# A hybrid Mamba and attention layer on eight cores: the step size dt multiplies the decay blocks instead of x, and both directions are summed before the diagonal product

**Profiler page.** The page is one execution under the profiler, slowest core; times in us unless marked ns, Lnnn a source line. Parts: engine busy times, 40 slices in busy tenths (PEclk is TensorE's granted clock), DMA queues, the critical chain, the costliest instruction groups (busy, mean ns, idle before and its releaser), DMA issues. The chain is left out here.

```text
span 804.9 us, 10283 instructions; the slowest of 8 cores (790.6 to 804.9 us)
## 1 busy us (share of the span) xinstructions
PE 740.5 (92%) x3824; PEld 615.9 (77%) x3824; DVE 609.5 (76%) x781; ACT 424.1 (53%) x616; POOL 194.1 (24%) x271
## 2 busy tenths in 40 slices
PE   3999999999999999999999997997899997499996
PEld 3997788888888888888888766885677775278885
DVE  4643998788797777967878586787687776589996
ACT  5634255644434334344443555765576654378874
POOL 1000122507152171522716581200212210100000
PEclk9999999999999999999999998999999999799999
DMA  8725113121303212052131367449010008999993
GB/s 249 227 51 151 53 53 104 53 106 53 98 28 105 72 53 99 28 157 73 53 99 35 103 189 237 135 133 297 4 53 26 2 0 251 318 339 319 341 318 125
DMA packets 29585, 104.40 MB, mean 130 GB/s; under 512 B 3936, under 2 KB 4320, under 8 KB 29408
## 3 DMA queue, kind: packets, MB, share of 16 engines
q1 hardware_dynamic: 28512, 100.61, 40.0%
q0 software_dynamic: 1024, 3.15, 1.5%
HBM read 102.17 MB, written 1.57 MB: 129 GB/s over the span
## 5 line engine op out<-in xcount | busy, mean ns | idle before, releaser
L189 DVE TENSOR_TENSOR w_lo<-w_raw,w_hi 128x1024 fp32r<-128x1024 f32 x117 | 150.1, 1311 | 66.3 <-ACT w_hi L185 65.7
L199 PE MATMUL proj<-hT_hi,w_hi 128*128 128x512 f32 x384 | 154.9, 403 | 3.8 <-DVE w_lo L189 2.6
L185 ACT ACTIVATE w_hi<-w_raw 128x1024 fp32r<-128x1024 f32 x117 | 120.1, 1056 | 61.4 <-PE proj L201 33.3
L200 PE MATMUL proj<-hT_lo,w_hi 128*128 128x512 f32 x384 | 151.7, 395 | 0.0
L201 PE MATMUL proj<-hT_hi,w_lo 128*128 128x512 f32 x384 | 150.9, 393 | 0.0
L739 DVE SCALAR_TENSOR_TENSOR conv_sum<-conv_in,vec,conv_sum 128x1024 f32<-128x1024 f32 x96 | 129.4, 1348 | 3.4
L199 PEld LDWEIGHTS proj<-hT_hi,w_hi 128*128 128x128 f32 x384 | 72.2, 188 | 20.6 <-DVE w_lo L189 3.0
L201 PEld LDWEIGHTS proj<-hT_hi,w_lo 128*128 128x128 f32 x384 | 72.2, 188 | 16.6
L200 PEld LDWEIGHTS proj<-hT_lo,w_hi 128*128 128x128 f32 x384 | 72.3, 188 | 15.4
L524 POOL TENSOR_TENSOR conv_in<-conv_in,vec 128x14 f32<-128x14 f32 x48 | 12.3, 257 | 240.4 <-ACT conv_in L631 240.4
L682 ACT ACTIVATE conv_sum<-conv_sum 128x1024 f32<-128x1024 f32 x24 | 25.5, 1061 | 81.9 <-DVE conv_sum L739 81.9
(11 more groups left out here) (378 smaller groups left out, 1762.1 us busy)
## 6 DMA issues: line engine op xcount, KB each, us to landing
w_raw<-in_stream SPq DMA_DIRECT2D x123, 512.0 KB, 5.1
w_raw_more<-in_stream SPq DMA_DIRECT2D x50, 512.0 KB, 16.3
n_x<-in_x SPq DMA_DIRECT2D x8, 512.0 KB, 9.0
group_rows<-in_rows POOLq DMA_DIRECT2D x8, 256.0 KB, 4.3
scratch_y<-y_off POOLq DMA_DIRECT2D x8, 128.0 KB, 3.3
probs<-scratch_y SPq DMA_DIRECT2D x1, 1024.0 KB, 8.1
n_row<-in_rows SPq DMA_DIRECT2D x1, 512.0 KB, 7.5
gate_ssm<-in_rows SPq DMA_DIRECT2D x1, 512.0 KB, 7.0
```

The lines of the kernel that those rows point to most:

```text
L185: self.nc.scalar.activation(self.hi_of(n)[:], self.raw_of(n)[:], ACT.Copy).then_inc(self.hi_done, 1)
L189: self.nc.vector.tensor_tensor(self.lo_of(n)[:], self.raw_of(n)[:], self.hi_of(n)[:].bitcast(F32), ALU.subtract).then_inc(self.lo_done, 1)
L199: pe.matmul(out, a[0], b[0], start=start, stop=False)
L200: pe.matmul(out, a[0], b[1], start=False, stop=False)
```

**Old kernel.**

| | before |
|---|---|
| time, median of 3 runs (lowest to highest) | 802.64 us (800.62 to 804.68) |
| the profiled execution: its time, span of its slowest core | 806.82 us, 804.9 us |
| PE busy | 740.5 us (92%) |
| PEld busy | 615.9 us (77%) |
| DVE busy | 609.5 us (76%) |
| ACT busy | 424.1 us (53%) |
| POOL busy | 194.1 us (24%) |
| between 247 and 391.6 us (three times 48.2 us): PE, DVE, ACT, POOL busy | 144.4, 113.4, 60.4, 53.4 us |
| granted TensorE clock there | 1.00 |

**Computes.**

```python
def ssd_chunked(x, dt, a_coef, B, C):
    ...
    xs = (x * dt[..., None]).reshape(b, c, L, g, hg, p)
    la_cum = jnp.cumsum((dt * a_coef).reshape(b, c, L, g, hg), axis=2)
    ...
    seg = la_cum[:, :, :, None] - la_cum[:, :, None, :]
    decay_ls = jnp.exp(jnp.where(lower, seg, -jnp.inf))
    cb = jnp.einsum('bclgn,bcsgn->bclsg', Cc, Bc)
    y_diag = jnp.einsum('bclsgh,bcsghp->bclghp', cb[..., None] * decay_ls, xs)
    ...
    return (y_diag + y_off).reshape(b, s, nh, p)
...
        y_f = ssd_chunked(xh, dt_f, a_f, Bm, Cm)
        y_b = flip(ssd_chunked(flip(xh), flip(dt_b), a_b, flip(Bm), flip(Cm)))
        y = y_f + y_b + d_skip[l].astype(f32)[:, None] * xh
```

**Change tried.** dt no longer multiplies x on GpSimd. VectorE multiplies each of the eight decay blocks of a group (2 directions x 4 heads, 128 x 128) by its dt, a scalar per partition, and by the masked C-B product in one operation each, and then adds the backward blocks to the forward ones. TensorE makes one diagonal product a head, with `x_tok` itself, instead of two. `segments` makes two products of 512 columns instead of eight of 128. The table `after` gets a tile of its own, as `x_diag` is gone.

```diff
--- before.py
+++ after.py
@@ -400,7 +400,7 @@
         b_tok = [sb(f"b_tok{s}", [P, TT, P]) for s in range(2)]
         x_tok = sb("x_tok", [P, TT, GW])
         xs = [sb(f"x_weighted{s}", [P, 2, GW]) for s in range(4)]
-        x_diag = sb("x_diag", [P, 2, GW])
+        after_chunk = sb("la_after_chunk", [P, TT, 2 * HEADS])
         decay = sb("decay", [P, 2, HPG, P])
         steps_to = sb("la_by_column", [P, 2, HPG, P])
         cb_masked = sb("cb_masked", [P, 2, P])
@@ -437,7 +437,7 @@
 
         def quarter(q):
             return gates[q // 2][:, q % 2 * HALF:(q % 2 + 1) * HALF]
-        after = x_diag[:].rearrange("p a b -> p (a b)").rearrange("p (t h) -> p t h", t=TT)
+        after = after_chunk[:]
 
         rows_in, group_in, gate_in = sem("ssd_rows_in"), [sem(f"group_rows_in{s}") for s in range(2)], sem("gate_bias_in")
         pad_in, pad_done, conv_done, feat_done = sem("pad_in"), sem("pad_done"), sem("conv_done"), sem("feat_done")
@@ -448,7 +448,7 @@
         w_mm, w_exp, w_done = sem("state_weights_mm"), sem("state_weights_exp"), sem("state_weights_done")
         step_made, seg_mm, seg_exp = sem("la_by_column_done"), sem("seg_mm"), sem("seg_exp")
         cb_mm, cb_done, m_done = sem("cb_mm"), sem("cb_masked_done"), sem("decay_weighted")
-        xs_done, xs_used, xd_done, skip_done = sem("x_weighted_done"), sem("x_weighted_used"), sem("x_diag_done"), sem("y_skip_done")
+        xs_done, xs_used, skip_done, m_part = sem("x_weighted_done"), sem("x_weighted_used"), sem("y_skip_done"), sem("decay_part_weighted")
         states_added, state_copied, off_mm, diag_mm = sem("states_added"), sem("state_copied"), sem("off_mm"), sem("diag_mm")
         y_diag, off_done, y_done, y_sq, y_scale, y_out = sem("y_diag_added"), sem("y_off_scaled"), sem("y_gated"), sem("y_squared"), sem("y_scaled"), keep["y_out"]
         sin_in, sin_done, lat_sq, lat_mean, lat_rooted = sem("sin_in"), sem("sin_done"), sem("lat_squared"), sem("lat_mean"), sem("lat_rooted")
@@ -572,14 +572,6 @@
                 g = at(s, 5)
                 if g is not None:
                     pool.wait_ge(tok_done, 3 * g + 3)
-                    if g:
-                        pool.wait_ge(diag_mm, g)
-                    else:
-                        pool.wait_ge(w_mm, 1)
-                    for d in range(2):
-                        last = nc.gpsimd.tensor_tensor(heads(x_diag[:, d, :]), heads(x_tok[:, 0, :]),
-                                                       per_head(dt_tab[:, 0, group_heads(g, d)]), ALU.mult)
-                    last.then_inc(xd_done, 1)
                     pool.wait_ge(w_done, 1)
                     for p in range(1, 5 if in_psum(g) else TT):
                         weigh(g, p)
@@ -616,7 +608,7 @@
                 else:
                     if g and i == 1:
                         act.wait_ge(xs_done, g * (TT - 1))
-                        act.wait_ge(xd_done, g)
+                        act.wait_ge(diag_mm, g)
                         act.wait_ge(skip_done, g)
                     to = x_tok[:, :, (i - 1) * P:i * P]
                 nc.scalar.activation(to, turned[:].rearrange("p (t c) -> p t c", t=TT), ACT.Copy).then_inc(tok_done, 1)
@@ -917,8 +909,15 @@
                                             ALU.mult).then_inc(cb_done, 1)
                     dve.wait_ge(cb_done, g + 1)
                     dve.wait_ge(seg_exp, g + 1)
-                    nc.vector.tensor_tensor(decay[:], decay[:], cb_masked[:].unsqueeze(2).to_broadcast([P, 2, HPG, P]),
-                                            ALU.mult).then_inc(m_done, 1)
+                    for d in range(2):
+                        for h in range(HPG):
+                            q = d * HEADS + g * HPG + h
+                            last = nc.vector.scalar_tensor_tensor(out=decay[:, d, h, :], in0=decay[:, d, h, :],
+                                                                  scalar=dt_tab[:, 0, q:q + 1], in1=cb_masked[:, d, :],
+                                                                  op0=ALU.mult, op1=ALU.mult)
+                    last.then_inc(m_part, 1)
+                    dve.wait_ge(m_part, g + 1)
+                    nc.vector.tensor_tensor(decay[:, 0], decay[:, 0], decay[:, 1], ALU.add).then_inc(m_done, 1)
                 if s < UNITS:
                     gated_sum(s)
                 g = at(s, 6)
@@ -1037,9 +1036,8 @@
                 pe.wait_ge(step_made, g + 1)
                 pe.wait_ge(tok_done, 3 * g + 1)
                 for d in range(2):
-                    for h in range(HPG):
-                        q = (d * HPG + h) * P
-                        last = pe.matmul(turned[:, q:q + P], tri[:, 2 + d, :], steps_to[:, d, h, :], start=True, stop=True)
+                    last = pe.matmul(turned[:, d * HALF:(d + 1) * HALF], tri[:, 2 + d, :],
+                                     steps_to[:, d].rearrange("p h c -> p (h c)"), start=True, stop=True)
                 last.then_inc(seg_mm, 1)
 
             def states_mm(g, lo, hi):
@@ -1102,13 +1100,12 @@
                 g = at(s, 5)
                 if g is not None:
                     pe.wait_ge(m_done, g + 1)
-                    pe.wait_ge(xd_done, g + 1)
+                    pe.wait_ge(tok_done, 3 * g + 3)
                     if g == 0:
                         pe.wait_ge(w_exp, 2)
                     for h in range(HPG):
                         hs = slice(h * HD, (h + 1) * HD)
-                        for d in range(2):
-                            last = pe.matmul(right[:, hs], decay[:, d, h, :], x_diag[:, d, hs], start=d == 0, stop=d == 1)
+                        last = pe.matmul(right[:, hs], decay[:, 0, h, :], x_tok[:, 0, hs], start=True, stop=True)
                     last.then_inc(diag_mm, 1)
                 g = at(s, 8)
                 if g is not None:
```

**Outcome.**

| | before | after |
|---|---|---|
| time, median (lowest to highest) | 801.9 us (800.62 to 804.68) | 815.05 us (813.45 to 818.22) |
| span of the slowest core in the profile | 804.9 us | 811.4 us |

What follows compares the result with a forecast made beforehand. The prediction took TensorE to set the pace where the change acts, with VectorE's longer block not hidden. It summed 802.6 - 6.9 + 7.9 = 803.6 us and predicted 803.5 us, range 797 to 809.

Steps and rivals of the forecast that it cites:

- TensorE saves 0.87 us a group in diagonal products: Mamba stage, TensorE: eight diagonal products instead of sixteen give back 0.87 us a group, 6.9 us in eight groups.
- The merged products of cumulated steps give nothing: Mamba stage, TensorE: four 512-column instructions need as long as sixteen of 128 columns, 1.95 us; no gain.
- The block takes 1.75 us longer on VectorE: VectorE's decay block: 2.9 us for 1.2; TensorE waits behind the state additions, 0.75 to 1.75 us each, 7.9 in six groups.
- The last group is even: Last group: GpSimd's chain shortens by 2.2 us, VectorE's longer block delays the splits; taken as even.
- Nothing changes ahead of the first group: Start of the kernel up to the first group: the prediction's sum has no term for it.

Runs made afterwards that it cites:

- second profile of before: The kernel before, unchanged, profiled once more: 809.4 us.
- second profile of after: The kernel after, unchanged, profiled once more: median 836.5 us beside 821.9 of the kernel before, no interval.

**Why the prediction was wrong.**

The prediction was no clear change, 803.5 us with a range of 797 to 809; the kernel went from 801.9 to 815.05 us (1.0126 to 1.0182 of before). The main cause is VectorE's new block of eight scalar operations and an add in place of one product. It costs in three places: TensorE waits 7.5 us more for the state additions behind the block, the first group starts 4.5 us later, and the last group takes 4.2 us longer, 2.9 of them by the block. The prediction priced only the waits.

- **TensorE saves 0.87 us a group in diagonal products.** Right in the seven groups. With TensorE's part of the change alone (the backward direction inside a chunk left out), seven groups (from the first to the last product of cumulated steps) took 340.0 us instead of 346.3, 0.85 us each once the merged form's earlier last start (0.36 us) is taken out, and the kernel ran at 0.9944 of before (0.9921 to 0.9967).
- **The merged products of cumulated steps give nothing.** Right as far as shown: sixteen instructions of 128 columns took 1.95 us, four of 512 columns 1.88 us, and the 0.85 us above leaves nothing for them.
- **The block takes 1.75 us longer on VectorE (2.9 instead of 1.2), and TensorE waits for it behind the state additions, 7.9 us in six groups.** Right. The additions began 2.83 us after the block did, before 1.15 us; TensorE's waits for them went from 0.8 to 8.3 us. With the additions moved ahead of the block the waits vanished, and the seven groups took 338.0 us instead of 348.0. Waits and savings nearly cancelled in these groups (+1.7 us), as forecast.
- **The last group is even.** Wrong: this is the first step that failed. From the last product of cumulated steps to the attention stage the kernel took 51.8 us instead of 47.6 (means of eight cores). There the eight operations run beside GpSimd's state weights: 4.69 us instead of 2.19, the add 1.10 instead of 0.69. TensorE waited 2.91 us and its clock fell to 0.57 in the window behind. With that group alone computed as before, the stretch took 48.9 us, so 2.9 of the 4.2 us are the block's. The other 1.3 us also stand in the run with TensorE's part alone (48.9): 0.36 us is the merged form, the rest is not explained. The sum had credited the 0.87 us of saved products in this group too, and the traces show no gain there. The prediction set GpSimd's shorter chain against VectorE's longer block and priced that block at its undisturbed length. The Trainium skill, "SBUF — State Buffer", section "Who interferes with whom", states that a VectorE instruction with two inputs in SBUF, the on-chip memory, contends with a GpSimd instruction that reads SBUF. The trace agrees for the eight operations, 2.19 us alone and 4.69 us beside GpSimd. It hardly shows for the single product of before, which also reads two tiles in SBUF: 1.23 us alone and 1.27 us beside GpSimd's product of x and dt. There the measurement decides, and why the two forms differ so much was not tested. That the block suffers beside GpSimd shows in a second place: with the additions moved, it took 4.4 us instead of 2.9 in the one group where it ran partly beside GpSimd.
- **Nothing changes ahead of the first group.** The sum assumed it silently, and it is the second step that failed: the cores reached the first product of cumulated steps 4.5 us later (107.7 against 103.2 us, means). About 1 us of that is there before the stage's small loads are issued (the first of them at 59.8 instead of 58.7 us, means; 59.4 to 59.9 in the eight profiled executions with the longer VectorE block, 58.2 to 59.0 in the three without it). The last small load of the stage lands later after its issue (means over the cores 9.1 to 9.9 us in those eight, 6.8 to 7.2 us in the three), VectorE waits for it ahead of the split of the weights, and TensorE waits 4.1 us instead of 1.5 (means; 4.98 and 1.72 on the slowest cores), with a clock of 0.50 from 78 to 84 us on the slowest core. With only the dt bias and the A rows awaited there, that product came at 102.5 us. With VectorE's block alone put into the kernel before (dt then enters twice), it came at 107.9 us, so the lateness comes with that block, though the block itself runs only later. How a longer VectorE program makes a load land later was not found, and stays open.

The sum of the three parts is 4.5 + 1.7 + 4.2 = 10.4 us up to the attention stage, of 13 us measured (10 to 15). The rest can't be assigned: the one profile pair with the same clock shows the attention and the tail 4 us shorter after the change, but its execution of before took 4.9 us more than the median of before. The repair supports the account: with the additions moved and the rows awaited apart, the change ran at 0.9919 of before (0.9863 to 0.9976). The kernel before with its rows awaited apart was not measured.

**What to carry to other kernels.**

Price work added to an engine at each place where it stands: in the full pipeline, in the first stage and in the last group its neighbours differ, and an operation of two SBUF inputs that takes 0.27 us in one place took 0.59 us beside GpSimd in another, while one long product lost only 0.04 us beside a different GpSimd product. When a longer block cannot be avoided, put what another engine waits for ahead of it in the queue; here three moved lines took 10 us off the seven groups. Mark the same instruction in both traces (first, last, start of the next stage) on all cores before you explain a difference: the loss may lie ahead of the code that changed.

**What was not expected of the hardware.**

- The landing time of a 4 KB load went from about 7 to about 9.5 us with a change to VectorE's program that runs tens of us later.
- A granted clock of 0.81 of full speed appears in nine of the eleven profiles, for some 160 us at a time, on pairs of cores or more. In the tail it does not depend on the change: from 520 to 540 us and from 600 to 640 us all eight cores of the second profile of before had it, and none in the first. In the Mamba stage it appeared only in kernels that keep TensorE's long waits, in four of their five profiles, on 2, 2, 4 and 4 of eight cores, which took 364 to 372 us for the seven groups instead of 348 to 356; none in the first profile of after. It had set in by 242 to 250 us on ten of these twelve cores, shortly behind the longest wait (2.5 us), and by 88 us on the other two. None of the 24 cores in the profiles of before and of TensorE's part alone, and none of the 24 in those with the additions moved, showed it in that stage. Core 2 of the second profile of after, windows as above:

```profile
220.00:240.00 20.00, 17.46 (x97) 14.86 (x96) 18.32 (x36) 6.46 (x13) 7.06 (x16) 1.00 0.32 73
...
260.00:280.00 20.00, 20.00 (x94) 17.36 (x94) 13.35 (x21) 9.75 (x13) 3.63 (x7) 0.81 0.32 88
```

  The Trainium skill, "TensorE: Matmul & The Clock Gate", section "Seeing it yourself", tells of a peak-current limit at 13/16 of the clock for a whole die; the level agrees with the 0.81 here, but here two cores of a die kept 1.00 (core 0 of the same die took 348.0 us). Whether the waits bring it on in the Mamba stage was not tested; nothing above rests on it.
